# A two-layer trunk on one core: x in four column quarters between the first weight tiles, most constants behind them, the first squares on GpSimd

### What is the reference?

```python
def rms_norm(x, g):
    xf = x.astype(jnp.float32)
    y = xf * lax.rsqrt(jnp.mean(xf * xf, axis=-1, keepdims=True) + NORM_EPS)
    return (y * g.astype(jnp.float32)).astype(x.dtype)

def reference(...):
    h = x                                    # (1, 256, 2048) float32
    for layer in range(DEPTH):               # 2
        ...
            h = h + fox_conformer_mixer(rms_norm(h, norm_mix0[i]), w_in0[i], ...)   # h @ w_in first
        ...
        h = h + swiglu_ffn(rms_norm(h, norm_ffn[layer]), ...)
    return rms_norm(h, final_norm)
```

### What does the change do?

x is loaded in four quarters of 512 columns, each issued by SyncE just ahead of the first group's weight chunk that multiplies it, without a wait between. Only the gain vector of the first norm is loaded and transposed ahead; the other 14 rows and the small gate weights are issued behind the first group's four weight chunks, and transposed on TensorE after the third chunk. Quarters 0 and 1 are transposed ahead of the first matmul; quarters 2 and 3 after the upper-half matmuls of chunks 0 and 1, into the `aux` banks. ScalarE copies 512 columns at a time. Gain, upper and lower half of a quarter are put between the conversions of the weight chunks. The squares for the first norm move from ScalarE and VectorE to GpSimd, a quarter at a time; the sum over channels on TensorE comes after chunk 3 instead of 2, and the root and reciprocal in the second group.

```diff
-            for half, landed in enumerate((x_half, x_in)):
-                cols = slice(half * D // 2, (half + 1) * D // 2)
-                sp_e.dma_start(stage[:, :, cols], x[0, :, cols].rearrange("(t p) d -> p t d", p=P)).then_inc(landed, 16)
+            def load_x(c):
+                cols = slice(c * GW, (c + 1) * GW)
+                sp_e.dma_start(stage[:, :, cols], x[0, :, cols].rearrange("(t p) d -> p t d", p=P)).then_inc(x_in[c], 16)
+
+            def load_constants():
+                sp_e.dma_start(wsm[:, :, 0:HEADS0], w_in0[0, :, F_COL:F_COL + HEADS0]
+                               .rearrange("(k p) n -> p k n", p=P)).then_inc(wsm_in[0], 16)
+                rows = [(norm_mix1, G_MIX1, 16), (norm_ffn, G_FFN0, 32), (final_norm, G_FINAL, 16), (conv_b0, CB, 8),
...
+                sp_e.dma_start(brow[:, 40:72], dt_bias1).then_inc(const_in, 16)
...
                 for c in range(NCH):
+                    if is_first(G):
+                        load_x(c)
+                    else:
...
                     sp_e.dma_start(raw[:, c, 0:g.kc], w[r0:r0 + g.kc * P, col].rearrange("(k p) n -> p k n", p=P))\
                         .then_inc(raw_in[c], 16)
-            sp_e.wait_ge(x_half, 16)
+                if is_first(G):
+                    load_constants()
...
+            for c in range(NCH):
+                quarter = xT[:, 4 * c:4 * c + 4].rearrange("p k t -> p (k t)")
+                pool.wait_ge(x_copied, 2 * c + 2)
+                if c:
+                    pool.wait_ge(sq_tree, c - 1)
+                apart(pool)
+                nc.gpsimd.tensor_tensor((sq_new if c else sq_sum)[:], quarter, quarter, ALU.mult).then_inc(sq_tiles, 1)
+                if c:
+                    pool.wait_ge(sq_tiles, c + 1)
+                    apart(pool)
+                    nc.gpsimd.tensor_tensor(sq_sum[:], sq_sum[:], sq_new[:], ALU.add).then_inc(sq_tree, 1)
+            pool.wait_ge(sq_tree, 3)
+            apart(pool)
+            nc.gpsimd.tensor_tensor(sq_sum[:, 0:2 * T], sq_sum[:, 0:2 * T], sq_sum[:, 2 * T:4 * T], ALU.add).then_inc(sq_tree, 1)
+            pool.wait_ge(sq_tree, 4)
+            apart(pool)
+            nc.gpsimd.tensor_tensor(sq_acc[:], sq_sum[:, 0:T], sq_sum[:, T:2 * T], ALU.add).then_inc(sq_added, KT)
...
-            rows = [(norm_mix0, G_MIX0, 16), (norm_mix1, G_MIX1, 16), (norm_ffn, G_FFN0, 32),
...
+            act.dma_start(vrow[G_MIX0:G_MIX0 + KT, 0, :], norm_mix0[0].rearrange("(a b) -> a b", b=P)).then_inc(gain_in, 16)
+
+            def x_copy(c):
+                for n in range(2):
+                    act.wait_ge(x_trans, 2 * c + n + 1)
+                    k = 4 * c + 2 * n
+                    nc.scalar.activation(xT[:, k:k + 2].rearrange("p k t -> p (k t)"), aux[2 * (c % 2) + n][:], ACT.Copy)\
                         .then_inc(x_copied, 1)
-            for k in range(0, 8, 2):
-                x_copy(k)
-            act.wait_ge(const_pe, 6)
...
-            for k in range(8, KT, 2):
-                x_copy(k)
-            act.wait_ge(const_step, N_CONST)
-            for c in range(4):
+
+            def x_high(c):
                 act.wait_ge(xn_ready, c + 1)
                 nc.scalar.activation(xs[:, 4 * c:4 * c + 4, 0, :], xn[:, c % 2], ACT.Copy).then_inc(xsh_ready, 1)
-                if c == 1:
-                    split_hi(0, 0, 4, 0)
+
+            def constants():
+                act.wait_ge(const_pe, 6)
+                nc.scalar.activation(vec[:, KT:NVEC], aux[1][:, 248 + KT:248 + NVEC], ACT.Copy).then_inc(const_cp, 1)
...
+                nc.scalar.activation(bias[:], aux[3][:, 256:328], ACT.Copy).then_inc(const_cp, 1)
+
+            act.wait_ge(const_step, N_CONST)
+            x_copy(0)
+            x_high(0)
+            split_hi(0, 0, 4, 0)
+            split_hi(0, 0, 4, 1)
+            x_copy(1)
+            x_high(1)
...
+                    if is_first(G - 1) and c == 0:
+                        act.wait_ge(const_cp, 4)
                     split(0)
                     tick(steps, 2 if s.deltanet and c < NCH - 1 else 0)
                     if c < NCH - 1 or not s.deltanet:
                         split(1)
+                    if is_first(G):
+                        if c in (1, 2):
+                            x_high(c + 1)
+                        if c < 2:
+                            x_copy(c + 2)
+                        if c == 3:
+                            constants()
...
-                    if s.name == "glu" and here.starts and c == 0:
-                        for half in range(2):
-                            nc.scalar.activation(sq_all[:, half * 2048:(half + 1) * 2048],
-                                                 xT[:, 8 * half:8 * half + 8].rearrange("p k t -> p (k t)"), ACT.Square)\
-                                .then_inc(sq_tiles, 1)
...
-                    if here.starts and c == NORM_AT(s) and g.norm is not None and g.kind != "resid" and s.name in NORMED:
-                        norm_act(act, g.norm)
+                    if norm_here(here, c):
+                        norm_act(act, s.groups[0].norm)
...
-            dve.wait_ge(const_step, N_CONST)
-            dve.wait_ge(const_cp, 4)
-            for c in range(4):
-                dve.wait_ge(x_copied, 4 * c + 4)
+            def x_gain(c):
                 if c >= 2:
                     dve.wait_ge(xs_ready, c - 1)
-                for k in range(4):
-                    kt = 4 * c + k
-                    last = nc.vector.tensor_scalar(xn[:, c % 2, k], xT[:, kt], vec[:, G_MIX0 + kt:G_MIX0 + kt + 1], None,
+                for k in range(4 * c, 4 * c + 4):
+                    if k % 2 == 0:
+                        dve.wait_ge(x_copied, k // 2 + 1)
+                    last = nc.vector.tensor_scalar(xn[:, c % 2, k % 4], xT[:, k], vec[:, G_MIX0 + k:G_MIX0 + k + 1], None,
                                                    ALU.mult)
                 last.then_inc(xn_ready, 1)
-                if c >= 1:
-                    first_lower(dve, c - 1)
-            first_lower(dve, 3)
+
+            dve.wait_ge(const_step, N_CONST)
+            dve.wait_ge(gain_pe, 1)
+            nc.vector.tensor_copy(vec[:, 0:KT], acc[:, 0, 0:KT]).then_inc(gain_cp, 1)
+            dve.wait_ge(gain_cp, 1)
+            x_gain(0)
+            first_lower(dve, 0)
+            x_gain(1)
             split_lo(0, 0, 4, 0)
             split_lo(0, 0, 4, 1)
+            first_lower(dve, 1)
             steps = [iter(())]
 
...
+                    if is_first(G) and c in (1, 2):
+                        first_lower(dve, c + 1)
+                        if c == 1:
+                            x_gain(3)
+                    if is_first(G - 1) and c == 0:
+                        dve.wait_ge(const_cp, 4)
...
+                    if is_first(G) and c == 0:
+                        x_gain(2)
+                    if norm_here(here, c):
+                        norm_dve(dve, s.groups[0].norm)
...
-                    if s.name == "glu" and here.starts and c == 0:
-                        dve.wait_ge(sq_tiles, 2)
...
-                        nc.vector.tensor_tensor(sq_acc[:], sq_all[:, 0:T], sq_all[:, T:2 * T], ALU.add).then_inc(sq_added, KT)
-                    if here.starts and c == NORM_AT(s) and s.name in NORMED:
-                        norm_dve(dve, g.norm)
...
+            def x_turn(c):
+                pe.wait_ge(x_in[c], 16)
+                if c >= 2:
+                    pe.wait_ge(x_copied, 2 * c - 2)
+                for k in range(4 * c, 4 * c + 4):
                     for t in range(TT):
-                        last = tr(acc[:, (k // 2) % 4, h * T + t * P:h * T + (t + 1) * P],
-                                  stage[:, t, (k + h) * P:(k + h + 1) * P], ident[:])
-                last.then_inc(x_trans, 1)
+                        last = tr(x_bank(k)[:, t * P:(t + 1) * P], stage[:, t, k * P:(k + 1) * P], ident[:])
+                    if k % 2:
+                        last.then_inc(x_trans, 1)
+
+            def constants():
+                pe.wait_ge(const_in, 16 * 14)
+                pe.wait_ge(x_copied, 2 * NCH)
+                tr(aux[1][:, 248:248 + NVEC], vrow[0:NVEC, 0, :], ident[0:NVEC, 0:NVEC]).then_inc(const_pe, 1)
...
+                mm(aux[3][:, 256:328], ones[0:1, :], brow[:], start=True, stop=True).then_inc(const_pe, 1)
...
+            pe.wait_ge(gain_in, 16)
+            tr(acc[:, 0, 0:KT], vrow[0:KT, 0, :], ident[0:KT, 0:KT]).then_inc(gain_pe, 1)
+            x_turn(0)
+            x_turn(1)
...
-            pe.wait_ge(const_cp, 4)
...
-                                    pe.wait_ge(x_copied, KT)
+                                    pe.wait_ge(gain_cp, 1)
                                 else:
...
+                        if is_first(G) and c < 2 and not low:
+                            x_turn(c + 2)
+                    if is_first(G) and c == 2:
+                        constants()
+                    if is_first(G - 1) and c == 0:
```

(81 more changed lines are left out.)

### Where does the old version spend its time?

The page is one execution under the profiler, slowest core; times in us unless marked ns, Lnnn a source line. Parts: engine busy times, 40 slices in busy tenths (PEclk is TensorE's granted clock), DMA queues, the critical chain, the costliest instruction groups (busy, mean ns, idle before and its releaser), DMA issues. The chain is left out here.

```text
span 2777.5 us, 42793 instructions
## 1 busy us (share of the span) xinstructions
PE 2717.8 (98%) x15987; PEld 2371.9 (85%) x15987; DVE 1882.6 (68%) x2418; ACT 1406.7 (51%) x2143; POOL 522.8 (19%) x474
## 2 busy tenths in 40 slices
PE   7999999999999999999999999999999999999998
PEld 6878888888888888887888878878888888888887
DVE  5899675655555556888789787886765555555545
ACT  5567544444444444565474664745444444444444
POOL 0000241111211124311020110211521212101215
PEclk9999999999999999999999999999999999999999
DMA  6554355555555555565454544653555555555543
GB/s 214 171 182 137 136 183 186 193 182 197 182 196 183 194 180 184 181 214 180 147 200 160 196 159 150 216 198 122 197 184 195 186 193 184 194 183 194 185 171 131
DMA packets 246076, 501.10 MB, mean 180 GB/s; under 512 B 10919, under 2 KB 11528, under 8 KB 244648
## 3 DMA queue, kind: packets, MB, share of 16 engines
q1 hardware_dynamic: 237504, 473.99, 50.6%
q0 software_dynamic: 5616, 24.75, 2.7%
q10 hardware_dynamic: 2808, 0.38, 0.1%
HBM read 491.64 MB, written 7.44 MB: 180 GB/s over the span
## 5 line engine op out<-in xcount | busy, mean ns | idle before, releaser
L1020 DVE TENSOR_TENSOR w_lo<-raw,w_hi 128x1024 fp32r<-128x1024 f32 (+1 forms) x912 | 1148.2, 1294 | 672.1 <-ACT w_hi L575 670.5
L575 ACT ACTIVATE w_hi<-raw 128x1024 fp32r<-128x1024 f32 (+1 forms) x912 | 907.1, 1037 | 910.6 <-PE acc L1900 899.7
L1907 PE MATMUL acc<-xs,w_hi 128*128 128x512 f32 x5120 | 1273.8, 396 | 26.7 <-DVE ut L1026 12.4
L1907 PEld LDWEIGHTS acc<-xs,w_hi 128*128 128x128 f32 x5120 | 934.6, 189 | 217.6 <-issue 20.4
L1900 PEld LDWEIGHTS acc<-xs,w_lo 128*128 128x128 f32 x5120 | 665.3, 191 | 35.0 <-DVE w_lo L1020 5.9
L1900 PE MATMUL acc<-xs,w_lo 128*128 128x256 f32 x5120 | 684.2, 283 | 3.3 <-DVE w_lo L1020 3.3
L1907 PE MATMUL acc<-hs,w_hi 128*128 128x512 f32 x1920 | 467.5, 392 | 5.3 <-ACT w_hi L575 3.4
L1907 PEld LDWEIGHTS acc<-hs,w_hi 128*128 128x128 f32 x1920 | 351.5, 189 | 72.1 <-ACT w_hi L575 3.6
L582 ACT ACTIVATE tmp<-acc 128x256 f32<-128x256 f32 x448 | 168.7, 382 | 266.6 <-PE acc L1900 210.3
L1900 PEld LDWEIGHTS acc<-hs,w_lo 128*128 128x128 f32 x1920 | 251.4, 191 | 12.5
L1900 PE MATMUL acc<-hs,w_lo 128*128 128x256 f32 x1920 | 255.2, 282 | 0.0
(11 more groups left out here) (303 smaller groups left out, 1471.9 us busy)
## 6 DMA issues: line engine op xcount, KB each, us to landing
raw<-in_w_in SPq DMA_DIRECT2D x136, 1024.0 KB, 5.1
raw<-in_w_gate SPq DMA_DIRECT2D x88, 1024.0 KB, 5.0
raw<-in_w_up SPq DMA_DIRECT2D x88, 1024.0 KB, 5.1
raw<-in_w_down SPq DMA_DIRECT2D x64, 1024.0 KB, 5.0
raw<-in_w_out SPq DMA_DIRECT2D x48, 1024.0 KB, 5.0
raw<-in_w_down SPq DMA_DIRECT2D x32, 768.0 KB, 4.2
L<-g_rows POOLq DMA_DIRECT2D x4, 1536.0 KB, 9.2
I<-g_rows POOLq DMA_DIRECT2D x4, 1536.0 KB, 6.5
```

The lines of the kernel that those rows point to most:

```text
L575: nc.scalar.activation(w_hi[:, c % 2, k], raw[:, c, k], ACT.Copy).then_inc(hi_ready, 2 if kc == 1 else 1)
L1020: nc.vector.tensor_tensor(w_lo[:, c % 2, k], raw[:, c, k], w_hi[:, c % 2, k].bitcast(F32), ALU.subtract).then_inc(lo_ready, 2 if kc == 1 e ...
L1907: mm(acc[:, m, :], w_hi[:, c % 2, k, cols], r[:, kk], start=kk == 0, stop=end, skip_group_check=True)
```

### What were the times without the change?

| what | value |
|---|---|
| time, median of three | 2777.54 us (2777.49 to 2781.68) |
| span of the profiled execution | 2777.5 us, 42793 instructions |
| TensorE (PE) busy | 2717.8 us, 98% of the span |
| VectorE (DVE) busy | 1882.6 us, 68% |
| ScalarE (ACT) busy | 1406.7 us, 51% |
| GpSimd (POOL) busy | 522.8 us, 19% |
| TensorE busy in the first 10 us, the second, the third, the fourth | 2.54, 3.98, 9.33, 10.00 us |
| data moved | 501.10 MB, 180 GB/s over the span |

### Did it help?

Run time stayed within half a per cent, up by 0.21%.

| | before | changed |
|---|---|---|
| median of 20 executions each, us | 2779.03 (2774.32 to 2781.68) | 2784.57 (2781.64 to 2787.99) |
| ratio of the times | 1 | 1.0021, 95% interval 1.0014 to 1.0027 |
| span of the profiled execution, us | 2777.5 | 2783.5 (its time: 2785.28) |
| TensorE in the first 25 us, busy us | 11.51 | 14.28 |
| TensorE in the next 25 us, busy us | 24.33 | 18.34 |

A forecast was written before the change was run, and what follows sets the result against it. The prediction took TensorE to bound the kernel, busy 98% of the span. An earlier first matmul (7.6 us), less transposes (2.0 and 1.0), plus a saved wait (0.7) and clock (0.3), gave 5.6 us: 2771.9 us, range 2768.0 to 2776.5.

The forecast's parts named there:

- 7.6 - 2.0 - 1.0 + 0.7 = 5.3 us: First group on TensorE: earlier first weight matmul, less transposes of two x quarters and of constants, plus a saved wait.
- The premise: Whole kernel: TensorE is busy 98% of the span, and what it doesn't do is nearly all at the start.
- The first matmul at 12.2 us: Start of the first group: the first weight matmul on TensorE starts near 12.2 us, 7.6 us earlier.
- the 5.9 assumed: Load of x at the start: the first quarter, half the bytes of a half, lands at 5.9 us.
- What is given back: TensorE, between matmuls: transposes of two x quarters, 1.0 us each, and of the constants, about 1.0 us, now cost time.
- The wait for the first lower weights: TensorE in the first group: its 0.67 us wait for the first lower weights should go.
- The clock: First 16 matmuls on TensorE: 5.88 us against the second chunk's 3.82; of the 2.06 us, 0.3 counted as won.
- The way to the other side: First group: quarters' work between weight conversions, beside GpSimd's squares, makes TensorE wait 6 us, giving 2778; slower had chance 0.07.
- the forecast of 5.6 us won: Whole kernel: 5.3 us from the sum and 0.3 from the clock make it 5.6 us faster, 2771.9 us.

### Why was the prediction wrong?

**The main cause.** The first norm's squares on GpSimd block VectorE, on which TensorE waits. With only the squares put back on ScalarE and VectorE, and x, constants and order as changed, the kernel took 2774.45 us, 4.9 us less than the kernel before (2779.32 beside it); as changed it took 2784.57, where the kernel before took 2779.03 beside it. In the first group TensorE waited 7.2 us for lower halves of x and of the weights from VectorE as changed, and not at all with the squares put back. With only the squares moved to GpSimd and nothing else changed, the kernel before took 2789.9 us.

**The step that failed** is the sum "7.6 - 2.0 - 1.0 + 0.7 = 5.3 us", the earlier first matmul less the transposes given back plus a wait saved. It had no term for GpSimd's squares: the gains and lower halves on the way were priced by rows in which GpSimd was idle, and the quarters' work between the weight conversions was taken to make TensorE wait nowhere. Beside GpSimd a subtraction of 1024 columns took 2176 ns on average instead of 1218, a gain of 256 columns 789 instead of 348; TensorE stood idle up to 4.76 us for them and ran at half clock (granted 0.50, 1.2 GHz) from about 40 to 46.8 us. The balance up to the second group: 5.5 us won at the first matmul; against it 6.6 in waits (7.23 as changed, 0.67 before), 2.1 in transposes of x, 1.8 in those of the constants, 1.7 in 16 lower matmuls at half clock and 0.4 in the first 16 upper matmuls. That is 7.1 us lost on balance, and the traces show 7.3.

**The premise** that TensorE's idle time lies nearly all at the start was misread. Of 59.7 us in which it was not busy before (2777.5 - 2717.8), 14.2 lie in the first 30 us, and some 25 between 1200 and 2000 us. That an early gain stays to the end did hold: with the squares put back the kernel was 4.9 us ahead at the second group's start and 4.8 by the spans.

**The first matmul at 12.2 us.** It came at 14.36. Of the 2.2 us, 1.6 are the four gains of the first quarter: they took 2.78 us instead of 1.14, the last of them behind GpSimd's first square. Without GpSimd's squares the matmul came at 12.61, so the rest of the chain was 0.4 us short, in part by luck. It left out ScalarE's table load of 1.28 us, which began only when the first pair of tiles was transposed, at 6.49 us as changed, so that the first copy began at 7.79; in the kernel before it stood in the same place, ahead of the first copy, from 7.76 us. And x's first quarter was there at 5.2 to 5.3 us, 0.6 to 0.7 earlier than the 5.9 assumed, which hid about half of that.

**What is given back.** Two sets of transposes of x were forecast at 1.0 us each and took 1.04, and those of the constants, forecast at about 1.0, took 1.05 us in the kernel with the squares back (as changed 1.82, at half clock). These terms hold.

**The wait for the first lower weights** was to go (0.7 us). With GpSimd on the squares it stayed (0.56 us) and three more came; with the squares back it went.

**The clock**, counted as 0.3 us won: the first 16 upper matmuls took 5.88 us before, 6.29 as changed, 5.25 and 6.71 in the kernels with the squares back and without squares. There is no steady gain in them, and the term should have been nought; the fall to half clock at 40 us, which cost 1.7 us in the lower matmuls of the third chunk and 0.8 in the transposes of the constants, was not foreseen.

**The way to the other side.** The prediction named it as quarters queued between conversions "and beside GpSimd's squares", 2 us at three quarters, 2778 us. The order did no harm: with the squares back TensorE had no wait for it. GpSimd's squares did, so the danger was real, though slower by over 0.2% had been given a chance of 0.07. Its 6 us of waits are near the 7.2 measured; 2778 was too little because it left out the first matmul, 1.8 us later for GpSimd's square (14.36 against 12.61), and the 2.5 us at half clock. Without GpSimd's part the forecast of 5.6 us won compares with 4.9 measured.

### What carries over to other kernels?

Before an elementwise operation is moved to GpSimd because VectorE is the busier engine, look at what VectorE does meanwhile: if that feeds the engine that bounds the kernel, price each VectorE instruction at its own time plus a GpSimd instruction that it may stand behind, not at its time alone. Busy shares hide this, since a blocked instruction counts as busy (VectorE 1882.6 us before and 1892.3 as changed, 68% both); the mean of one shape with GpSimd idle and with GpSimd active shows it. And a change of several parts deserves a run of each part: here one part won 4.9 us and another lost it twice over.

### What did the runs show of the hardware?

The blocking works both ways: GpSimd's sum of 1024 columns took 2.43 us in the kernel before with its squares on GpSimd, and 3.36 us in the changed kernel where a subtraction of VectorE had begun 0.11 us earlier. So the two take turns: a subtraction stands behind a square, the sum behind that subtraction, the next subtraction behind the sum. It reaches VectorE's gains as well, which have one tensor input and a column of factors: a gain of 0.35 us took 1.98 and ended 0.15 us after GpSimd's square.

The granted clock of the profile reads 1.00 from the start, yet the first weight matmuls of every kernel that starts them at 12 to 14 us run at about half pace at first, with no fall of the clock on record. These windows of the kernel with the squares back on ScalarE and VectorE show it:

```profile
13.00:14.00 1.00, 1.00 (x3) 0.75 (x3) 0.97 (x4) 0.48 (x1) 0.00 (x0) 1.00 1.05 389
14.00:15.00 1.00, 1.00 (x4) 0.78 (x3) 1.00 (x2) 0.80 (x1) 0.00 (x0) 1.00 1.05 385
...
16.00:17.00 1.00, 1.00 (x6) 0.80 (x5) 1.00 (x2) 1.00 (x2) 0.00 (x0) 1.00 1.07 393
```

3 or 4 matmuls touch a microsecond at 13 to 15 us and 6 at 16 to 17, at the same 1.00; in the kernel before 3 or 4 touched each microsecond from 20 to 24 us, at a granted clock of 0.50. Its 16 first upper matmuls took 5.25 us, those of the second chunk 3.82. Where the engine has only just begun, the pace of the matmuls tells more than that column.
